# Attention scores in two sets of three banks, one maximum for both stripes, and squares of four heads at a time

## The chip, the cores and the metric

The kernel runs on one core of a Trainium2 chip. The metric is the device time of one execution in microseconds, as the median of three runs. One further execution was recorded by the hardware profiler, and all times "at" something below are microseconds from the start of that recording.

## What is computed

Two layers of a hybrid trunk over 512 latent and 256 context tokens of width 1,024. Each layer is a SwiGLU block, a mixing step and a second SwiGLU block. The mixing step projects the tokens once and feeds three groups: differential attention with 4 heads, a convolution module and Fourier mixing. The change touches the attention. Each head has two score maps (here called stripe 0 and stripe 1), both over the same values:

```python
def diff_scores_to_out(qb, k, v, lam):
    s = jnp.einsum('bhiqd,bhikd->bhiqk', qb, k, preferred_element_type=jnp.float32) * (HEAD_DIM ** -0.5)
    p = jax.nn.softmax(s, axis=-1)
    p_diff = p[:, :, 0] - lam * p[:, :, 1]
    return jnp.einsum('bhqk,bhkd->bhqd', p_diff.astype(v.dtype), v)

def diff_head_norm(o, g_subln, lam_init):
    o = rmsnorm(o, g_subln) * (1.0 - lam_init)
    return o.reshape(o.shape[0], o.shape[1], V_WIDTH)
```

Latent queries attend to all 768 tokens, context queries to the 256 context tokens. Layer 1 has no context queries, since only the latent stream is returned.

## The kernel before

The instructions of each engine are written out in order, and semaphores tie the engines together. `Plan` numbers TensorE's results (the semaphore `products`) and gives each a PSUM bank out of 8.

Attention works on units: one head and 128 queries. `units_of` lists them, for each head four latent units and in layer 0 two context units, so 24 in layer 0 and 16 in layer 1. The first two (`EARLY_UNITS`) have their scores taken during the Fourier and convolution products before; from unit 2 on, `attention` on TensorE and the loops over `i` on ScalarE and VectorE walk together. In step i:

- TensorE turns a pair of normed heads (`turn_o`, from i = 10 on in every second step), takes the scores of unit i (`score`), transposes the first three 128-column parts of unit i-2's probabilities (`turn_p(0)`, which waits for VectorE's `combine` of that unit), multiplies unit i-3's probabilities with V into bank 7, and transposes the other three parts (`turn_p(1)`). Both `turn_p` groups and `turn_o` use bank 6, so each waits until ScalarE or VectorE has emptied it.
- ScalarE copies a turned pair (`head_high`), squares one head (`square_o`, with the sum over 128 elements from its accumulator), copies the first transposes (`copy_p`), takes the exponent of stripe 0 (`exponent(i, 0)`), copies the second transposes, and takes the exponent of stripe 1.
- VectorE finishes a turned pair (`head_low`, which empties bank 6), takes the negated maxima of unit i's scores (`maximum`, one reduction for each stripe of a latent unit), combines unit i-1 (`combine`: reciprocal, ratio, one pass over 768 elements), and takes unit i-3's output out of bank 7 (`take_o`).
- GpSimd makes the scales of four heads at a time (`head_scales`), when the sums of their squares are there.

The scores of a latent unit fill two slots of two banks, 384 columns in each bank, and a context unit fills one slot, a bank for each stripe. There are three slots, banks 0 to 5. `score_slots` hands them out in turn, so a latent unit reuses the slot of the first exponent of the unit before, and waits for it.

ScalarE and VectorE also split four blocks of `w_out` (`split(("out", l, ...))`) into a high and a low part for the output projection: blocks 0, 1 and 2 in the loop, ScalarE's part in steps 4, 7 and 10, VectorE's in steps 5, 8 and 11, and block 3 after it. SP loads each following weight block when the split two blocks before is done. The products before attention go through banks 4 to 7 in turn (`place` in `Plan.mix`), and `attention` first waits until banks 4 and 5 are empty.

Of the kernel before, what the change touches and what calls it, by code (L numbers as in the profile page):

```python
# [150 lines left out]

def score_slots(l):

    out, n, busy_until = [], 0, [0, 0, 0]
    for i, (h, s, t) in enumerate(units_of(l)):
        mine = [(n + k) % 3 for k in range(2 if s == 0 else 1)]
        if i != EARLY_UNITS - 2:
            n += len(mine)
        out.append((mine, max(busy_until[x] for x in mine)))
        for k, x in enumerate(mine):  # L160
            busy_until[x] = 2 * i + (k + 1 if s == 0 else 2)
    return out


def maxima_before(l, i):

    return sum(2 if s == 0 else 1 for x in range(l) for h, s, t in units_of(x)) \
        + sum(2 if s == 0 else 1 for h, s, t in units_of(l)[:i])

# [3 lines left out]
BATCH = 4  # L173
# [37 lines left out]
class Plan:  # L211
# [189 lines left out]
    def mix(self, l):  # L401
# [33 lines left out]
        self.before_scores.append(list(self.uses))  # L435
        banks = itertools.cycle(range(4, 8))

# [70 lines left out]
def trunk(nc, a):  # L508
# [4 lines left out]
    with ctx:  # L513
# [134 lines left out]
        cvar = at("cvar", [128, 8], F, col_at + 320)  # L648
        ojunk = at("ojunk", [128, 2, 128], F, col_at + 384)
        a_lo = at("a_lo", [128, HEADS, TOK], R, E + 4 * S3)  # L650
# [65 lines left out]
        diag_ready = sem("diag_ready")  # L716
        osq_done = sem("osq_done")
        o_scaled = sem("o_scaled")
        head_hi_done = sem("head_hi_done")
        max_done = sem("max_done")  # L720
        exp_done = sem("exp_done")
        p_ready = sem("p_ready")
# [392 lines left out]
        def _(pool):  # L1115
# [104 lines left out]
        def _(pe):  # L1220
# [352 lines left out]
            def fourier(l):  # L1573
# [48 lines left out]

                for b in range(4):

                    pe.wait_ge(bank_free[b], plan.before_scores[l][b])
# [45 lines left out]
            def score(l, i):  # L1671

                h, s, t = units_of(l)[i]
                mine, need = score_slots(l)[i]
                if t == 0 and s == 0:

                    pe.wait_ge(q_ready, HEADS * l + h + 1)
                    pe.wait_ge(k_ready, HEADS * l + h + 1)
                    wait_freed(pe, ("K", l, h, 1))
                if need:  # L1680

                    pe.wait_ge(exp_done, 2 * units_before(l) + need)
                o = mix_segs(l)[s][0] + 128 * t
                if s == 0:
                    parts = [(st, 2 * mine[st] + half, 384 * half, 384) for half in range(2) for st in range(2)]
                else:
                    parts = [(st, 2 * mine[0] + st, LAT, CTX) for st in range(2)]
                for st, b, ko, n in parts:
                    r = slice(64 * st, 64 * st + 64)
                    last = mm(ps[:, b, 0:n], qT[r, h, o:o + 128], kT[r, h, ko:ko + n],  # L1690
                              start=True, stop=True, skip_group_check=True)
                last.then_inc(products, 1)
# [96 lines left out]
        def _(act):  # L1789
# [261 lines left out]
            def mix(l):  # L2051
# [44 lines left out]
                u_before = units_before(l)  # L2096
                slots = score_slots(l)

# [7 lines left out]
                def exponent(i, st):  # L2106
                    h, s, t = us[i]
                    mine = slots[i][0]
                    act.wait_ge(max_done, maxima_before(l, i) + (st + 1 if s == 0 else 1))
                    dst = e0[i % 3][:] if st == 0 else e1[i % 2][:]  # L2110
                    if s == 0:
                        dst = dst.rearrange("p (b n) -> p b n", b=2)
                        src = ps[:, 2 * mine[st]:2 * mine[st] + 2, 0:384]
                    else:
                        dst = dst[:, 0:CTX]
                        src = ps[:, 2 * mine[0] + st, 0:CTX]
                    act_fn(dst, src, ACT.Exp, bias=nb[:, i % 2, st:st + 1], scale=1.0,
                           accum_out=esum[:, i % 16, st:st + 1]).then_inc(exp_done, 1)

                def square_o(u):  # L2120

                    wait_freed(act, ("O", l, u))
                    if u_before + u >= 2:

                        act.wait_ge(osq_done, u_before + u - 1)
                    act_fn(ojunk[:, u % 2, :], onorm[:, u % 8, :], ACT.Square, accum_out=osq[:, u % 8:u % 8 + 1]).then_inc(osq_done, 1)

# [153 lines left out]
        def _(dve):  # L2281
# [503 lines left out]
            def mix(l):  # L2785
# [123 lines left out]
                def maximum(i):  # L2909
                    h, s, t = us[i]  # L2910
                    wait_products(dve, ("score", l, i))
                    p, mine = i % 2, score_slots(l)[i][0]
                    if s == 0:
                        for st in range(2):
                            dve_.reduce_max(nb[:, p, st:st + 1], ps[:, 2 * mine[st]:2 * mine[st] + 2, 0:384], AX.XY,  # L2915
                                            negate=True).then_inc(max_done, 1)
                    else:
                        dve_.reduce_max(nb[:, p, :], ps[:, 2 * mine[0]:2 * mine[0] + 2, 0:CTX], AX.X,
                                        negate=True).then_inc(max_done, 1)

# [77 lines left out]
                for i in range(EARLY_UNITS, len(us) + OT_LAG):  # L2998
# [171 lines left out]
```

## Time and profile before

| | us |
|---|---|
| median of three runs | 2636.8 (2636.55 to 2639.59) |
| profiled execution | 2638.57 |
| its span, first to last instruction | 2636.7 |
| attention loop of layer 0, first score to first product of w_out | 92.0 |
| attention loop of layer 1, the same | 69.0 |

The two loops are 6% of the span. The rest is the SwiGLU blocks and the projections, in which TensorE is busy nearly without gaps. In the rows below, PE is TensorE's matmuls, DVE VectorE, ACT ScalarE, POOL GpSimd, SPq the queue of SyncE; L1690 is line 1690 of the kernel. Where a row holds several instructions of a kind in succession, its duration runs from the first start to the last end. The bracket at a row's end is the idle time of the engine before it, and what ended it.

### The profile page before, as it was taken

The numbers are of one execution on the slowest core, as the hardware profiler recorded it, in microseconds if no ns is written. First come the engines' busy times: TensorE is split into PE (matmuls) and PEld (weight loads), VectorE is DVE, ScalarE is ACT, GpSimd is POOL, SyncE is SP. The second block draws the span as 40 slices with busy tenths as digits, with TensorE's granted clock in tenths as the row PEclk, the third lists the DMA queues.
The fourth block names the chain that finished last, engine by engine and source line by source line (L and its number), as shares of the span: only waits on it lengthen the run. The fifth ranks groups of instructions, "written<-read, shape, count | busy, mean of one in ns | idle before, by whom it ended". The sixth has DMA issues, their size and how long they took to land. (4 is left out here: it accounts for less than half of the span.)

```text
span 2636.7 us, 42699 instructions
## 1 busy us (share of the span) xinstructions
PE 2554.9 (97%) x15356; PEld 2363.0 (90%) x15356; DVE 2069.8 (79%) x3414; ACT 1012.5 (38%) x1854; POOL 163.7 (6%) x314
## 2 busy tenths in 40 slices
PE   6999999999997999999999899999998998999999
PEld 5899999988965889999999799999997866989998
DVE  5688888887958388888888888777768956688885
ACT  4333433333147333422332433234324256344443
POOL 2000000020003200000000200000002003100001
PEclk8999999999999999999999999999999999999999
DMA  8234323332111113333334123343232201223332
GB/s 295 64 120 136 116 92 114 124 104 64 55 57 49 33 56 105 117 93 115 123 103 136 48 90 119 98 130 119 91 104 72 88 24 47 79 83 109 99 101 79
DMA packets 192361, 253.97 MB, mean 96 GB/s; under 512 B 7278, under 2 KB 130268, under 8 KB 192220
## 3 DMA queue, kind: packets, MB, share of 16 engines
q1 hardware_dynamic: 192220, 252.07, 30.4%
q8 instruction: 91, 1.49, 0.2%
q14 instruction: 50, 0.41, 0.1%
HBM read 249.95 MB, written 2.10 MB: 96 GB/s over the span
## 5 line engine op out<-in xcount | busy, mean ns | idle before, releaser
L1211 PE MATMUL ps<-h_hi,w_hi 128*128 128x384 f32 (+2 forms) x2368 | 790.5, 334 | 21.9 <-DVE h_lo L2326 18.2
L1213 PE MATMUL ps<-h_hi,w_lo 128*128 128x384 f32 (+2 forms) x2368 | 785.3, 332 | 0.0
L1212 PE MATMUL ps<-h_lo,w_hi 128*128 128x384 f32 (+2 forms) x2256 | 749.3, 332 | 0.0
L1211 PEld LDWEIGHTS ps<-h_hi,w_hi 128*128 128x128 f32 x2368 | 449.3, 190 | 53.6 <-issue 22.5
L1213 PEld LDWEIGHTS ps<-h_hi,w_lo 128*128 128x128 f32 x2368 | 449.3, 190 | 20.7
L1212 PEld LDWEIGHTS ps<-h_lo,w_hi 128*128 128x128 f32 x2256 | 428.0, 190 | 19.2 <-issue 1.0
L1811 ACT ACTIVATE w_hi<-raw 128x512 fp32r<-128x512 f32 x464 | 279.7, 626 | 420.8 <-PE ps L1213 327.8
L2468 DVE TENSOR_TENSOR w_lo<-raw,w_hi 128x512 fp32r<-128x512 f32 x464 | 307.5, 684 | 14.8 <-ACT w_hi L1811 14.8
L1211 PE MATMUL ps<-t_hi_all,w_hi 128*128 128x384 f32 x864 | 292.1, 338 | 0.0
L1213 PE MATMUL ps<-t_hi_all,w_lo 128*128 128x384 f32 x864 | 292.0, 338 | 0.0
L1212 PE MATMUL ps<-t_lo_all,w_hi 128*128 128x384 f32 x864 | 291.9, 338 | 0.0
L2391 DVE SCALAR_TENSOR_TENSOR side_acc<-side_raw,ccol,side_acc 128x512 f32<-128x512 f32 x364 | 258.1, 745 | 8.5 <-DMA side_raw<-in_w_ada 8.3
L2586 DVE SCALAR_TENSOR_TENSOR xT<-ps,gate,xT 128x384 f32<-128x384 f32 (+3 forms) x400 | 180.9, 504 | 83.4 <-PE ps L1213 83.3
L1811 ACT ACTIVATE w_hi<-w_sum 128x512 fp32r<-128x512 f32 x216 | 133.4, 626 | 229.7 <-DVE w_sum L926 121.8
L1211 PE MATMUL ps<-even_hi_all,w_hi 128*128 128x384 f32 (+2 forms) x576 | 197.7, 343 | 2.2 <-DVE even_lo_all L2565 2.2
L1213 PE MATMUL ps<-even_hi_all,w_lo 128*128 128x384 f32 (+2 forms) x576 | 195.2, 339 | 0.0
L1212 PE MATMUL ps<-even_lo_all,w_hi 128*128 128x384 f32 (+2 forms) x576 | 194.4, 337 | 0.0
L1203 POOL TENSOR_TENSOR sqsum<-sqsum,sq 128x256 f32<-128x256 f32 (+1 forms) x84 | 86.9, 1038 | 1684.7 <-ACT sq L1821 1679.5
L2468 DVE TENSOR_TENSOR w_lo<-w_sum,w_hi 128x512 fp32r<-128x512 f32 x216 | 147.7, 684 | 19.6 <-ACT w_hi L1811 19.6
L1212 PEld LDWEIGHTS ps<-t_lo_all,w_hi 128*128 128x128 f32 x864 | 162.2, 188 | 0.0
L1211 PEld LDWEIGHTS ps<-t_hi_all,w_hi 128*128 128x128 f32 x864 | 162.2, 188 | 0.0
L1213 PEld LDWEIGHTS ps<-t_hi_all,w_lo 128*128 128x128 f32 x864 | 162.2, 188 | 0.0
(276 smaller groups left out, 3994.1 us busy)
## 6 DMA issues: line engine op xcount, KB each, us to landing
side_raw<-in_w_ada SPq DMA_DIRECT2D x240, 256.0 KB, 2.7
raw<-in_w_ffn_gate SPq DMA_DIRECT2D x44, 1024.0 KB, 5.4
raw<-in_w_ffn_up SPq DMA_DIRECT2D x44, 1024.0 KB, 5.4
raw<-in_w_ffn_down SPq DMA_DIRECT2D x44, 1024.0 KB, 5.0
raw<-in_w_in SPq DMA_DIRECT2D x14, 1024.0 KB, 5.3
ada_buf<-in_w_ada SPq DMA_DIRECT2D x12, 1024.0 KB, 12.4
raw<-in_w_out SPq DMA_DIRECT2D x8, 1024.0 KB, 5.7
raw<-in_w_in SPq DMA_DIRECT2D x8, 512.0 KB, 7.2
```

What stands on the lines that cost most here:

```text
L1203: nc.gpsimd.tensor_tensor(sqsum[:, o:o + n], sqsum[:, o:o + n], square_of(q, s, j), ALU.add)\
L1211: mm(out, wh, xh, start=start, stop=False, skip_group_check=reopened)
L1212: mm(out, wh, xl, start=False, stop=False, skip_group_check=reopened)
L1213: return mm(out, wl, xh, start=False, stop=stop, skip_group_check=reopened)
L1811: act_fn(ring_part(w_hi, key(g)), part_source(key(g)), ACT.Copy).then_inc(w_hi_done, 1)
L2391: ins = stt(out=side_acc[:, v, :], in0=side_raw[k % 2][:], scalar=c, in1=side_acc[:, v, :], op0=ALU.mult, op1=ALU.add)
L2468: tt(ring_part(w_lo, key(g)), part_source(key(g)), ring_part(w_hi, key(g)).bitcast(F), ALU.subtract)\
L2586: ins = stt(out=xT[:, j, o:o + n], in0=ps[:, bank_of(key(x)), at_:at_ + n], scalar=gate[:, f // 2, i, j, v:v + 1], in1=xT[:, j, o:o + n], ...
```

## The change

The scores get two sets of three banks, 0 to 2 and 3 to 5; both early units use the first set, and from unit 2 on the sets alternate. A latent unit's stripe 0 takes the first 768 columns of its set without a gap and stripe 1 the next 768, so the middle bank holds the end of one and the beginning of the other. The products are issued in a new order, and the one that writes stripe 0's part of the middle bank waits, by the new semaphore `early_keys`, for the one that writes stripe 1's part. One reduction takes both maxima. A score waits for both exponents of the last unit in its set. Squares of four heads are one ScalarE instruction, and VectorE sums them (`sum_heads`). The split of w_out's block 2 moves from the loop to after it. The products before attention go through banks 3 to 7.

```diff
+def score_sets(l):
+    out, last = [], {}
+    for i in range(len(units_of(l))):
+        mine = 0 if i < EARLY_UNITS else (i + 1) % 2
+        out.append((mine, 2 * last[mine] + 2 if mine in last else 0))
+        last[mine] = i
+    return out
...
-        banks = itertools.cycle(range(4, 8))
+        banks = itertools.cycle(range(3, 8))
...
-        ojunk = at("ojunk", [128, 2, 128], F, col_at + 384)
+        ojunk = at("ojunk", [128, BATCH, 128], F, h_lo_at + 3 * S3)
...
-                pool.wait_ge(osq_done, units_before(l) + u0 + BATCH)
+                pool.wait_ge(osq_done, units_before(l) // BATCH + b + 1)
...
-                    parts = [(st, 2 * mine[st] + half, 384 * half, 384) for half in range(2) for st in range(2)]
+                    parts = [(0, 0, 0, 0, 512), (1, 1, 256, 0, 256), (1, 2, 0, 256, 512), (0, 1, 0, 512, 256)]
...
+                    if s == 0 and (st, b) == (0, 1):
+                        pe.wait_ge(early_keys, latents_before(l, i) + 1)
...
-                for b in (4, 5):
+                for b in (3, 4, 5):
                     pe.wait_ge(bank_free[b], plan.before_att[l][b])
...
-                    act.wait_ge(max_done, maxima_before(l, i) + (st + 1 if s == 0 else 1))
+                    act.wait_ge(max_done, u_before + i + 1)
...
-                def square_o(u):
+                def square_heads(u):
+                    at_, b = (u - BATCH + 1) % 8, (u_before + u) // BATCH
                     wait_freed(act, ("O", l, u))
+                    if b:
+                        act.wait_ge(osq_done, b)
+                    act_fn(ojunk[:], onorm[:, at_:at_ + BATCH, :], ACT.Square).then_inc(heads_squared, 1)
...
-                    if 0 <= i - O_LAG - 1 < len(us):
-                        square_o(i - O_LAG - 1)
+                    if 0 < i - O_LAG <= len(us) and (i - O_LAG) % BATCH == 0:
+                        square_heads(i - O_LAG - 1)
...
-                    if i in (4, 7, 10):
-                        split(("out", l, (4, 7, 10).index(i)))
+                    if i in (4, 7):
+                        split(("out", l, (4, 7).index(i)))
+                split(("out", l, 2))
                 split(("out", l, 3))
...
-                        for st in range(2):
-                            dve_.reduce_max(nb[:, p, st:st + 1], ps[:, 2 * mine[st]:2 * mine[st] + 2, 0:384], AX.XY,
-                                            negate=True).then_inc(max_done, 1)
+                        both = pflat[:, 512 * bank:512 * bank + 2 * TOK].rearrange("p (s n) -> p s n", s=2)
...
+                    dve_.reduce_max(nb[:, p, :], both, AX.X, negate=True).then_inc(max_done, 1)
...
+                def sum_heads(u):
+                    at_ = (u - BATCH + 1) % 8
+                    dve.wait_ge(heads_squared, (u_before + u) // BATCH + 1)
+                    dve_.reduce_sum(osq[:, at_:at_ + BATCH], ojunk[:], AX.X).then_inc(osq_done, 1)
...
                         take_o(i - O_LAG)
-                    if i in (5, 8, 11):
-                        split(("out", l, (5, 8, 11).index(i)))
+                    if 0 < i - O_LAG <= len(us) and (i - O_LAG) % BATCH == 0:
+                        sum_heads(i - O_LAG - 1)
+                    if i in (5, 8):
+                        split(("out", l, (5, 8).index(i)))
+                split(("out", l, 2))
```

## Rows read from the trace of the kernel before

**Rows 1.** The page: TensorE's busy time; one kind of load, issue to landing.

```profile
PE 2554.9 (97%) x15356; PEld 2363.0 (90%) x15356; DVE 2069.8 (79%) x3414; ACT 1012.5 (38%) x1854; POOL 163.7 (6%) x314
...
raw<-in_w_ffn_gate SPq DMA_DIRECT2D x44, 1024.0 KB, 5.4
```

**Rows 2.** Stretches, both loops: length, busy time by engine PE PEld DVE ACT POOL, clock.

```profile
778.07:870.10 92.03, 73.34 (x498) 51.25 (x499) 73.31 (x139) 68.09 (x187) 28.00 (x92) 1.00 0.11 35
2155.34:2224.35 69.01, 58.80 (x412) 42.51 (x411) 58.62 (x97) 54.42 (x129) 21.69 (x56) 1.00 0.15 47
```

**Rows 3.** Waits, two rows of layer 0, two of layer 1: us, times, longest.

```profile
PE ps L1690 <- ACT e L2117: 5.5, 10, 1.3
PE ps L1525 <- ACT pT L2103: 4.6, 6, 1.7
...
PE ps L1525 <- ACT pT L2103: 3.7, 5, 1.2
PE ps L1690 <- ACT e L2117: 1.6, 4, 0.6
```

**Rows 4.** Groups by shape, layer 0's loop: busy, mean ns; idle before.

```profile
L2915 DVE TENSOR_REDUCE nb<-ps 128x1 f32<-128x768 f32 x28 | 25.5, 951 | 6.4 <-PE ps L1690 6.4
...
L2126 ACT ACTIVATE ojunk<-onorm 128x128 f32<-128x128 f32 x23 | 7.1, 309 | 2.5 <-DVE onorm L2987 2.0
...
L2918 DVE TENSOR_REDUCE nb<-ps 128x2 f32<-128x512 f32 x8 | 5.5, 686 | 2.6 <-PE ps L1690 2.6
```

**Rows 5.** Timeline of VectorE, layer 1, maxima of units 9 to 11: start, us.

```profile
2186.59 1.81 DVE L2915 TENSOR_REDUCE nb<-ps 128x1 f32<-128x768 f32 x2
...
2190.97 1.82 DVE L2915 TENSOR_REDUCE nb<-ps 128x1 f32<-128x768 f32 x2 [0.27 <-PE ps L1690]
...
2194.62 1.82 DVE L2915 TENSOR_REDUCE nb<-ps 128x1 f32<-128x768 f32 x2 [0.19 <-PE ps L1690]
```

**Rows 6.** Timeline of ScalarE, the same stretch: first exponent, then a copy.

```profile
2187.57 0.90 ACT L2117 ACTIVATE e<-ps,nb 128x768 f32<-128x768 f32 x1 [0.93 <-DVE nb L2915]
...
2188.46 0.48 ACT L2103 ACTIVATE pT<-ps 128x384 f32<-128x384 f32 x1
```

**Rows 7.** Timeline of TensorE, the same stretch: turn, score, transposes, score.

```profile
2189.00 0.44 PE L1525 MATMUL ps<-ident,onorm 128*128 128x128 f32 x2 [1.21 <-ACT pT L2103]
2189.37 1.56 PE L1690 MATMUL ps<-kT,qT 64*128 64x384 f32 x8
...
2192.58 0.49 PE L1714 MATMUL ps<-ident,e 128*128 128x128 f32 x3
2193.01 1.56 PE L1690 MATMUL ps<-kT,qT 64*128 64x384 f32 x8
```

**Rows 8.** Timeline, entry to layer 1's loop: unit 2's score; the last subtraction before.

```profile
2155.34 1.56 PE L1690 MATMUL ps<-kT,qT 64*128 64x384 f32 x8
...
2156.17 0.75 DVE L2905 SCALAR_TENSOR_TENSOR h_lo<-ps,vcol,h_hi 128x512 fp32r<-128x512 f32 x1 [0.96 <-ACT h_hi L2177]
```

**Rows 9.** Timelines of SP, VectorE, TensorE and ScalarE around layer 1's output projection.

```profile
2200.30 0.37 SPq L985 DMA_DIRECT2D raw<-in_w_ffn_gate  x1
...
2239.90 2.29 DVE L2299 TENSOR_TENSOR w_lo<-raw,w_hi 128x2048 fp32r<-128x2048 f32 x1 [1.26 <-ACT w_hi L1800]
...
2248.64 0.28 PE L1211 MATMUL ps<-h_hi,w_hi 128*128 128x256 f32 x1
...
2250.25 1.90 ACT L1800 ACTIVATE w_hi<-raw 128x2048 fp32r<-128x2048 f32 x1
```

**Rows 10.** Timeline, layer 1: the last batch's scaling on GpSimd; TensorE's last turn.

```profile
2228.89 1.76 POOL L1182 TENSOR_SCALAR onorm<-onorm,nt_y 128x128 f32<-128x128 f32 x4
...
2234.35 0.60 PE L1525 MATMUL ps<-ident,onorm 128*128 128x128 f32 x4
```

**Rows 11.** Timeline of VectorE, layer 0: maxima of units 12 and 14.

```profile
820.35 1.82 DVE L2915 TENSOR_REDUCE nb<-ps 128x1 f32<-128x768 f32 x2 [0.51 <-PE ps L1690]
...
827.76 0.95 DVE L2915 TENSOR_REDUCE nb<-ps 128x1 f32<-128x768 f32 x1
```

More of the change, by code:

```diff
@@ L149, in units_of, with latents_before @@
     return [(h, s, t) for h in range(HEADS) for s in range(len(mix_segs(l))) for t in range(mix_segs(l)[s][1] // 128)]
[L152 to L161, printed above, removed]
-    return out
-def maxima_before(l, i):
-    return sum(2 if s == 0 else 1 for x in range(l) for h, s, t in units_of(x)) \
-        + sum(2 if s == 0 else 1 for h, s, t in units_of(l)[:i])
+def score_sets(l):
[4 more added lines that the diff above has]
+        last[mine] = i
+    return out
+def latents_before(l, i):
+    return sum(s == 0 for x in range(l) for h, s, t in units_of(x)) + sum(s == 0 for h, s, t in units_of(l)[:i])
 T_LAG, O_LAG, OT_LAG = 2, 3, 9
@@ L717, in trunk @@
         osq_done = sem("osq_done")
+        heads_squared = sem("heads_squared")
         o_scaled = sem("o_scaled")
@@ L720, in trunk @@
         max_done = sem("max_done")
+        early_keys = sem("early_keys")
         exp_done = sem("exp_done")
@@ L1621, in point_wise @@
                             last.then_inc(products, 1)
-                for b in range(4):
+                for b in range(3):
                     pe.wait_ge(bank_free[b], plan.before_scores[l][b])
@@ L1673, in score @@
                 h, s, t = units_of(l)[i]
-                mine, need = score_slots(l)[i]
+                mine, need = score_sets(l)[i]
                 if t == 0 and s == 0:
@@ L1684, in score @@
                 if s == 0:
-                    parts = [(st, 2 * mine[st] + half, 384 * half, 384) for half in range(2) for st in range(2)]
+                    parts = [(0, 0, 0, 0, 512), (1, 1, 256, 0, 256), (1, 2, 0, 256, 512), (0, 1, 0, 512, 256)]
                 else:
-                    parts = [(st, 2 * mine[0] + st, LAT, CTX) for st in range(2)]
-                for st, b, ko, n in parts:
+                    parts = [(st, st, 0, LAT, CTX) for st in range(2)]
+                for st, b, at_, ko, n in parts:
                     r = slice(64 * st, 64 * st + 64)
-                    last = mm(ps[:, b, 0:n], qT[r, h, o:o + 128], kT[r, h, ko:ko + n],
+                    if s == 0 and (st, b) == (0, 1):
+                        pe.wait_ge(early_keys, latents_before(l, i) + 1)
+                    last = mm(ps[:, 3 * mine + b, at_:at_ + n], qT[r, h, o:o + 128], kT[r, h, ko:ko + n],
                               start=True, stop=True, skip_group_check=True)
+                    if s == 0 and (st, b) == (1, 1):
+                        last.then_inc(early_keys, 1)
                 last.then_inc(products, 1)
@@ L2096, in mix @@
                 u_before = units_before(l)
-                slots = score_slots(l)
+                sets = score_sets(l)
                 def copy_p(u, half):
@@ L2107, in exponent @@
                     h, s, t = us[i]
-                    mine = slots[i][0]
-                    act.wait_ge(max_done, maxima_before(l, i) + (st + 1 if s == 0 else 1))
+                    bank = 3 * sets[i][0]
+                    act.wait_ge(max_done, u_before + i + 1)
                     dst = e0[i % 3][:] if st == 0 else e1[i % 2][:]
                     if s == 0:
-                        dst = dst.rearrange("p (b n) -> p b n", b=2)
-                        src = ps[:, 2 * mine[st]:2 * mine[st] + 2, 0:384]
+                        at_ = 512 * bank + TOK * st
+                        src = pflat[:, at_:at_ + TOK]
                     else:
                         dst = dst[:, 0:CTX]
-                        src = ps[:, 2 * mine[0] + st, 0:CTX]
+                        src = ps[:, bank + st, 0:CTX]
                     act_fn(dst, src, ACT.Exp, bias=nb[:, i % 2, st:st + 1], scale=1.0,
                            accum_out=esum[:, i % 16, st:st + 1]).then_inc(exp_done, 1)
-                def square_o(u):
+                def square_heads(u):
+                    at_, b = (u - BATCH + 1) % 8, (u_before + u) // BATCH
                     wait_freed(act, ("O", l, u))
-                    if u_before + u >= 2:
-                        act.wait_ge(osq_done, u_before + u - 1)
-                    act_fn(ojunk[:, u % 2, :], onorm[:, u % 8, :], ACT.Square, accum_out=osq[:, u % 8:u % 8 + 1]).then_inc(osq_done, 1)
+                    if b:
+                        act.wait_ge(osq_done, b)
+                    act_fn(ojunk[:], onorm[:, at_:at_ + BATCH, :], ACT.Square).then_inc(heads_squared, 1)
                 def head_high(u):
@@ L2911, in maximum @@
                     wait_products(dve, ("score", l, i))
-                    p, mine = i % 2, score_slots(l)[i][0]
+                    p, bank = i % 2, 3 * score_sets(l)[i][0]
                     if s == 0:
-                        for st in range(2):
-                            dve_.reduce_max(nb[:, p, st:st + 1], ps[:, 2 * mine[st]:2 * mine[st] + 2, 0:384], AX.XY,
-                                            negate=True).then_inc(max_done, 1)
-                    else:
-                        dve_.reduce_max(nb[:, p, :], ps[:, 2 * mine[0]:2 * mine[0] + 2, 0:CTX], AX.X,
-                                        negate=True).then_inc(max_done, 1)
+                        both = pflat[:, 512 * bank:512 * bank + 2 * TOK].rearrange("p (s n) -> p s n", s=2)
+                    else:
+                        both = ps[:, bank:bank + 2, 0:CTX]
+                    dve_.reduce_max(nb[:, p, :], both, AX.X, negate=True).then_inc(max_done, 1)
                 def combine(i):
```

## The prediction

> **What bounds the kernel now.** I read the page first: TensorE is busy for 97% of the span [rows 1], so whatever the change does must show in the two stretches where TensorE waits. The table by stretches gives them: the attention loops of layer 0 and of layer 1, 92.0 and 69.0 us, in which TensorE is busy for 73.3 and 58.8 us, VectorE for 73.3 and 58.6 and ScalarE for 68.1 and 54.4, with the clock granted in full (1.00, so 2.4 GHz) [rows 2]. No engine is the bound there. Three engines pass one unit along, and the longest ring of waits sets the step. The list of waits says which waits stop TensorE: before scores, for the exponent, 5.5 us in layer 0 and 1.6 in layer 1; before the turning of head outputs, for ScalarE's copy of the probabilities, 4.6 and 3.7 us [rows 3]. The change takes away the first kind. So the question is whether the second kind grows.
>
> **The step of one unit, from the rows.** In layer 1, two steps stand side by side. The step from unit 10's maxima to unit 11's takes 3.65 us [rows 5], and in it TensorE goes from score to score in 3.64 us with no gap: score, three transposes, the product with V, three transposes [rows 7]. So an undisturbed latent unit is at TensorE's own pace already, and a score that may start earlier wins nothing. The step from unit 9's maxima to unit 10's takes 4.38 us [rows 5], because a pair of heads is turned in it. Its ring is: maximum of stripe 0 (0.98 to the exponent's start), exponent of stripe 0 (0.89), copy of the second half of the last probabilities (0.54 to the turn's start, since the turn uses the bank that this copy frees), turn (0.37), score and maximum (1.60) [rows 5 to 7]. Those five make 4.38. From unit 10 on every second step has such a turn.
>
> **The change part by part.** *One maximum for both stripes.* Two reductions of 0.95 us run 1.82 together, and one of 512 elements takes 0.69 [rows 4, 5]; (0.951-0.686)/256 is 1.03 ns an element, so 1,536 elements take 0.951+768*1.03 = 1.74 us. VectorE saves 0.08 us a unit. But ScalarE's first exponent used to start after the first reduction, 0.91 us in, and now starts after all 1.74: it comes 0.83 us later. In a step without a turn this is hidden by TensorE's 3.64; in a step with one it is in the ring, and 4.38 becomes 5.21.
>
> *Two sets of three banks.* Score i no longer waits for the first exponent of unit i-1 but for the second of unit i-2, which is one exponent earlier. The upper bound of the gain is the whole wait, 7.1 us [rows 3]. It is taken where TensorE isn't itself late: beside context units, and behind a split of w_out (1.9 us on ScalarE, 2.29 on VectorE [rows 9]).
>
> *The new order of the score's products.* Stripe 0 now has 512 and then 256 columns, stripe 1 has 256 and then 512. Eight matmuls in 1.56 us [rows 7] are two stripes side by side, and each stripe keeps its 768 columns. The fourth product waits for the second, since both write the middle bank. The second covers the first third of stripe 1 (about 0.5 us), the fourth can't start before the first ends (two thirds, about 1.0 us), so I take 0; the other end is a third of 1.56, 0.52 us a score, if products no longer overlap. A saving is excluded, as no stripe gets shorter. The Trainium skill (TensorE: Matmul & The Clock Gate, "The cost: per-tile semaphore tail") puts each added increment at 26.3 ns. No row here shows that price; by it the 28 scores in the loops would add an estimated 0.7 us, which I leave out of the sum.
>
> *Squares of four heads.* ScalarE drops 40 squares of 0.31 us with their accumulator reads [rows 4] and gets 10. From 0.31 us at 128 and 0.90 at 768 elements [rows 4, 6] one of 512 takes about 0.66. ScalarE gains some 1.3 us in four units, but it isn't the bound. VectorE gets 10 sums of 512 elements, 0.69 each by the nearest row [rows 4], with a wait; behind it stand the next unit's `head_low` and maximum. VectorE is busy for 58.6 of 69.0 us there [rows 2], and a step with a turn that grows to 5.2 us has room for a sum, so I take most of them as hidden. If all nine inside the loops were on the path they would cost 6.2 us. GpSimd's scaling starts about 0.9 us later: of the last batch it ends at 2230.65 and TensorE turns it at 2234.35 [rows 10], so 3.7 us cover it.
>
> *The third w_out split leaves the loop.* Now it is issued after the last heads, ahead of the fourth. VectorE gets its 2.29 us at about 2237, where the fourth split runs at 2239.90; TensorE doesn't need the block until 2248.6, ScalarE's later split of the gate weights is at 2250.25 [rows 9]. Passed on the way are the two residual adds on VectorE (free, as eight banks are open) and SP's load of the gate weights, which waits for this split: issued at 2200.30 today, about 2241.7 then, right ahead of the next load in SP's queue, which waits for the fourth split's end at 2242.19 [rows 9]. A load of this size lands in 5.4 us [rows 1], alone by 2247.1 and, if it shares the engines with the next one, by some 5 us later, 2 late for ScalarE's split. TensorE doesn't wait on that split at once, so I take 0 and keep 2 us for the range.
>
> *Banks 3 to 7 for the Fourier and convolution products.* In layer 0 the last of those before attention is in a bank that unit 2's score has to wait for, before and after. In layer 1 there are 11 of them; over five banks the last one falls on bank 3, which unit 2's set now needs, where over four banks it fell on 6. The score of unit 2 starts at 2155.34 and would have to wait for the subtraction that ends at 2156.92 [rows 8]: +1.6 us, with nothing else for TensorE in its queue. The moved junk buffer costs nothing; the early units keep one set and one wait, as now.
>
> **The sum.** I laid out both layers unit by unit with these steps. *Layer 1:* entry +1.6; four turns (units 10, 12, 14 and the one behind the last unit) at +0.83 make +3.3; the third split gone from VectorE -2.3; one sum of heads between the two splits that stay +0.7, the others hidden; scores ready behind those two splits, -0.55 each, -1.1. Together +2.2 us. *Layer 0:* context units relieve TensorE, so the step before a turn gets shorter (3.64 to about 3.1, a group of transposes being 0.43 [rows 7]) and the step with the turn longer: the pair of steps from 820.35 to 827.76, 7.41 us [rows 11], becomes about 7.6. Five such pairs cost +0.7; the third split, which lies in a pair of steps with ScalarE's part ahead of it, gives -1.2; the eight units before the first turn -0.2; GpSimd's later scaling at the last turns +0.2. Together -0.5 us. Both: +1.7 us. The profiled execution took 2638.57 us (span 2636.7), so 2640.3 by its own time; it lies 1.8 above the median of the three runs, 2636.8, so I put the forecast at 2636.8+1.7 = 2638.5 us.
>
> **The rivals.** *Faster:* VectorE's and ScalarE's slack lets scores run a unit ahead, so that even the turns find their bank free. For it: all three engines have 18 to 24 us of slack in layer 0 and 10 to 15 in layer 1 [rows 2]. Against it: the turn's bank hangs on an exponent that starts later, not on the score. It takes 7.1 us of waits and 2.3 of a split, pays 1.6 at the entry: -7.8, so 2629.0. *Slower, turn and sums:* the sums of heads end up in the ring too, because VectorE must get to `head_low` before the bank of the turn comes free. Then the nine sums cost 6.2 us rather than 0.7, and five turns of layer 0 the full 0.83 (4.2 instead of 0.7): +1.7+5.5+3.5 less 2.3 of slack on VectorE in the undisturbed steps, about +8.4, so 2645.2. It decides from the point where VectorE is busy for more than the 5.2 us of such a step. *Slower, products no longer overlapping:* 28 scores at up to 0.52 us, +14.6 at most on top of 1.7: about 2653. It decides if the fourth product's wait is met later than the first product's end. *Not as described:* the one reduction could cost as much as two (+0.08 us a unit back, 2.2 us), which stays in the forecast's range.
>
> **How the numbers follow.** A difference under 0.2% (5.3 us) can't be told from no change for this kernel. The forecast, 2638.5 with its own range of 2632 to 2644, has 0.58; faster at 2629 has 0.17; turn and sums 0.18; products not overlapping 0.05; 0.02 is left for others. The range goes to the rivals, 2628 to 2647, and leaves the products' case and some tails out, about 0.18. Faster by over 0.2% needs under 2631.5: 0.17. Slower needs over 2642.1: the two slower cases with a little of the forecast's upper end, 0.24. Within: 0.59.
>
> **What would show it.** One reduction of 128x2 from 1,536 elements at 1.70 to 1.78 us; score matmuls still 1.56 us from first to last; TensorE's waits for the exponent before scores near 0, and those before turns grown from 8.3 us to 11 or more; steps with a turn in layer 1 at 5.2, without at 3.64; unit 2's score of layer 1 waiting for the subtraction of bank 3; attention of layer 0 within 1.5 us of 92.0 and of layer 1 some 2 longer from its entry. I am wrong if the steps with a turn stay at 4.4 us (then it is faster), if the sums stand between a turn and the next maximum (slower), or if the time moves outside the two loops.

## The result and the profile after

The changed kernel takes 2651.64 us (median of six runs, 2649.74 to 2653.64), the kernel before 2637.72 beside it: a ratio of 1.0053, with an interval from 1.0042 to 1.0063. It is 14 us slower. The forecast of 2638.5, with a range up to 2647, was wrong. The profiled execution took 2653.64 us, with a span of 2651.8.

The two loops as stretches, with the columns of [rows 2] (length, busy time of PE, PEld, DVE, ACT, POOL, then the granted clock, where 1.00 is 2.4 GHz and 0.50 is 1.2). PEld is TensorE's loading of weights, which runs beside its matmuls.

```profile
778.25:875.64 97.39, 80.06 (x498) 57.89 (x499) 73.37 (x130) 61.06 (x146) 27.05 (x92) 0.96 0.07 22
2163.33:2238.57 75.24, 65.69 (x410) 48.54 (x411) 56.54 (x84) 47.35 (x100) 18.16 (x56) 0.95 0.09 29
```

Against [rows 2] the loops are 5.4 and 6.2 us longer. ScalarE has 7 us less to do in each, as the change meant. TensorE is busy for 6.7 and 6.9 us more, with as many matmuls, and its clock is no longer granted in full. The next table sets the stretches of each kernel's trace side by side; all kernels but the first two are the experiments further down. An entry goes from score 0 to score 2, a loop from score 2 to the first product of w_out, by their starts in the timeline; the last column counts the stretches of some 3.4 us at 1.2 GHz in the two loops.

| kernel | entry, layer 0 | loop, layer 0 | entry, layer 1 | loop, layer 1 | all else | at 1.2 GHz |
|---|---|---|---|---|---|---|
| before | 35.51 | 92.03 | 24.07 | 69.01 | 2416.1 | 0 |
| changed | 36.06 | 97.39 | 26.33 | 75.24 | 2416.8 | 4 |
| swap_products | 33.86 | 91.45 | 25.73 | 70.37 | 2414.4 | 2 |
| old_banks | 36.10 | 97.36 | 24.71 | 73.58 | 2417.0 | 3 |
| warm_turns | 34.53 | 95.07 | 26.33 | 72.33 | 2415.5 | 1 |
| late_exponent | 33.87 | 105.17 | 24.07 | 78.90 | 2415.4 | 4 |
| squares_and_split | 35.51 | 92.13 | 24.10 | 69.26 | 2415.8 | 2 |
| swap_split_inside | 35.51 | 94.38 | 25.72 | 71.95 | 2415.5 | 3 |
| swap_single_squares | 33.86 | 91.81 | 25.72 | 70.56 | 2415.3 | 2 |
| turn_inside | 33.93 | 87.74 | 24.09 | 67.00 | 2416.1 | 3 |
| turn_inside_sums | 35.55 | 88.10 | 24.09 | 66.12 | 2416.2 | 2 |
| turn_elsewhere | 35.55 | 94.43 | 24.09 | 68.61 | 2418.6 | 1 |

The spans of the first two traces differ by 15.1 us, and only 0.7 of them lie outside the loops and their entries. The list of waits of the changed kernel no longer has the waits for an exponent before scores of [rows 3]. The waits before turns have grown from 4.6 and 3.7 us to 6.4 and 6.0, and in layer 1 a score waits for bank 3's subtraction. The rows below are one of layer 0 and two of layer 1:

```profile
PE ps L1523 <- ACT pT L2106: 6.4, 7, 2.2
...
PE ps L1523 <- ACT pT L2106: 6.0, 5, 2.0
...
PE ps L1691 <- DVE h_lo L2909: 1.6, 1, 1.6
```

The groups by shape of layer 0's loop, as in [rows 4]: the one maximum takes 1.755 us, the sum of four heads 0.675, their squares 0.628. The second row below was not expected: the score's loading of weights idles for 6.5 us, and what ends that is a product of the same line.

```profile
L2921 DVE TENSOR_REDUCE nb<-ps 128x2 f32<-128x1536 f32 x14 | 24.6, 1755 | 7.0 <-PE ps L1691 7.0
...
L1691 PEld LDWEIGHTS ps<-kT,qT 64*128 64x128 f32 x144 | 16.1, 187 | 12.3 <-PE ps L1691 6.5 <-issue 3.0 <-DVE h_lo L2909 1.5
...
L2995 DVE TENSOR_REDUCE osq<-ojunk 128x4 f32<-128x512 f32 x5 | 3.4, 675 | 0.0
L2129 ACT ACTIVATE ojunk<-onorm 128x512 f32<-128x512 f32 x5 | 3.1, 628 | 0.0
```

The timeline of layer 1, from one score to the next but one, answers [rows 5 to 7]:

```profile
2187.60 1.89 PE L1691 MATMUL ps<-kT,qT 64*128 64x512 f32 x8
...
2188.80 0.29 PEld L1691 LDWEIGHTS ps<-kT,qT 64*128 64x128 f32 x2 [0.46 <-PE ps L1691]
2189.43 0.55 PE L1717 MATMUL ps<-ident,e 128*128 128x128 f32 x3
...
2195.05 1.75 DVE L2921 TENSOR_REDUCE nb<-ps 128x2 f32<-128x1536 f32 x1
...
2196.83 0.90 ACT L2120 ACTIVATE e<-ps,nb 128x768 f32<-128x768 f32 x1 [1.75 <-DVE nb L2921]
2197.72 0.48 ACT L2106 ACTIVATE pT<-ps 128x384 f32<-128x384 f32 x1
...
2198.26 0.44 PE L1523 MATMUL ps<-ident,onorm 128*128 128x128 f32 x2 [2.04 <-ACT pT L2106]
2198.62 3.09 PE L1691 MATMUL ps<-kT,qT 64*128 64x512 f32 x8
```

A score lasts 1.89 us where it lasted 1.56 [rows 7]. Its last two loads of weights (the fourth product's, which waits for `early_keys`) come only 1.20 us after its start, and the next transposes follow when it ends: 0.33 us more. Behind a maximum, the exponent comes 1.78 us after the maximum's start, and the turn 3.21 after it, as the prediction's ring has it. TensorE stands for 2.04 us until that turn. The score behind it, at 2198.62, takes 3.09 us, for it runs at half the clock, as a row for each microsecond shows:

```profile
2197.00:2198.00 1.00, 0.00 (x0) 0.00 (x0) 0.96 (x2) 1.00 (x3) 0.91 (x2) 1.00 1.07 382
2198.00:2199.00 1.00, 0.74 (x5) 0.55 (x7) 0.43 (x2) 1.00 (x4) 0.80 (x3) 0.97 1.09 387
2199.00:2200.00 1.00, 1.00 (x5) 0.61 (x2) 0.48 (x1) 0.45 (x2) 0.00 (x0) 0.50 0.44 135
2200.00:2201.00 1.00, 1.00 (x4) 0.50 (x2) 0.00 (x0) 0.00 (x0) 0.00 (x0) 0.50 0.00 0
...
2202.00:2203.00 1.00, 1.00 (x9) 1.00 (x8) 1.00 (x1) 0.45 (x1) 0.00 (x0) 0.82 0.00 0
```

So three suspects stand: the products, which wait for each other; the late first exponent; and the clock.

### The profile page after: what moved, and what is told of

The parts are those of the page before. It is cut to its first block and busy times, and to the rows that moved or that the text cites. A ratio compares the mean times of both kernels' runs of the same rounds, so it can differ in the third digit from the quotient of the medians.

```text
span 2651.8 us, 42569 instructions
## 1 busy us (share of the span) xinstructions
PE 2571.5 (97%) x15356; PEld 2379.5 (90%) x15356; DVE 2074.2 (78%) x3392; ACT 1003.6 (38%) x1784; POOL 159.9 (6%) x314
```

## The experiments

### The products in another order

```diff
-parts = [(0, 0, 0, 0, 512), (1, 1, 256, 0, 256), (1, 2, 0, 256, 512), (0, 1, 0, 512, 256)]
+parts = [(1, 1, 256, 0, 256), (0, 0, 0, 0, 512), (1, 2, 0, 256, 512), (0, 1, 0, 512, 256)]
```

> The changed kernel with its first two score products exchanged, so that the one whose end the fourth waits for (256 columns) is issued first and the one of 512 columns second. Theory P (the increment of the 256-column product comes only when the 512-column product issued before it has ended, so the fourth product's weights are loaded late): the wait is met early, the score goes from 1.89 us back to about 1.56, the steps without a turn from 3.97 to 3.64 us, and the kernel gains 28 x 0.33 = up to 9 us, to about 2643. Theory Q (the two row groups simply share a bank badly, or a wait in the middle costs this much wherever it stands): the score stays at 1.8 to 1.9 us and the time within 2 us of 2651.6. Theory E (the late first exponent makes nearly all of the loss): the score may shorten, but the time gains under 3 us, because the steps with a turn hang on the exponent.

It takes 2639.52 us: 1.0009 of the kernel before, with an interval from 0.9999 to 1.0018. By the two ratios the exchange of two lines is worth 0.0044, or 11.6 us. The score is back at 1.56 us, the step without a turn at 3.63 and the one with a turn at 5.20 (TensorE's timeline in layer 1):

```profile
2196.11 1.56 PE L1691 MATMUL ps<-kT,qT 64*128 64x256 f32 x8
...
2199.74 1.56 PE L1691 MATMUL ps<-kT,qT 64*128 64x256 f32 x8
...
2204.57 0.44 PE L1523 MATMUL ps<-ident,onorm 128*128 128x128 f32 x2 [1.12 <-ACT pT L2106]
2204.94 1.55 PE L1691 MATMUL ps<-kT,qT 64*128 64x256 f32 x7
```

In the view of the score's line, the changed kernel has the row below; with the products exchanged there is no such row.

```profile
  PE ps L1691: 15.3, 32
```

Theory P holds, and Q and E fall. The gain is 2.6 us more than P's 9. The 0.33 us are paid in all 32 latent scores (10.6 us; the four in the entries count as well, 11.71 us between two of them becoming 12.04), and two of the four stretches at 1.2 GHz are gone from the trace.

### When the increments arrive

```diff
+if s == 0 and (st, b) == (0, 0):
+    last.then_inc(first_keys, 1)
...
+dve.wait_ge(early_keys, latents_before(l, i) + 1)
+dve_.memset(probe[:, 0:1], 0.0)
+dve.wait_ge(first_keys, latents_before(l, i) + 1)
+dve_.memset(probe[:, 1:2], 0.0)
 wait_products(dve, ("score", l, i))
```

> The changed kernel, where VectorE, ahead of each latent maximum, writes one scratch column as soon as the second product's increment (256 columns) comes, and another one at the first product's increment (512 columns): their starts show when the increments arrive. Theory P (increments come in the order of issue, so the second one waits for the first product's end): both writes follow each other within 0.15 us, about 1.1 to 1.25 us after the score's start. Theory D (an increment simply takes some 0.5 us after its product's end): the first write at about 1.2 us, the second one some 0.4 us later, at 1.6. Theory Q (the wait is met early, and something else holds the fourth product): first write at 0.7 to 0.9 us.

> The same two scratch writes in the kernel with the first two products exchanged, so the product of 256 columns is issued first. Theory P: first write 0.6 to 0.75 us after the score's start, second one at about 1.1 to 1.25. Theory D: first write at about 1.0, second one at about 1.6. In both cases the fourth product isn't held, and the score stays near 1.56 us.

The timeline at the first score of layer 1, where VectorE has nothing else to do; first the changed order, then the exchanged one:

```profile
2136.74 1.92 PE L1693 MATMUL ps<-kT,qT 64*128 64x512 f32 x8
...
2137.96 0.29 PEld L1693 LDWEIGHTS ps<-kT,qT 64*128 64x128 f32 x2 [0.49 <-PE ps L1693]
2137.97 0.06 DVE L2921 MEMSET probe<- 128x1 f32 x1 [14.61 <-PE ps L1693]
2137.98 0.06 DVE L2923 MEMSET probe<- 128x1 f32 x1
```

```profile
2128.65 1.56 PE L1693 MATMUL ps<-kT,qT 64*128 64x256 f32 x8
...
2129.41 0.06 DVE L2921 MEMSET probe<- 128x1 f32 x1 [14.16 <-PE ps L1693]
2129.85 0.06 DVE L2923 MEMSET probe<- 128x1 f32 x1 [0.37 <-PE ps L1693]
```

Issued second, the product of 256 columns reports 1.23 us after the score's start, together with the one of 512 columns (1.24). Issued first, it reports after 0.76, and the one of 512 after 1.20. A constant delay (theory D) would put 0.4 us between the two reports in the changed order, where there is 0.01. The two increments come in the order of issue, though the two products run in different rows of the array. The Trainium skill (TensorE: Matmul & The Clock Gate, Part 3, "The mechanism") says that matmuls end in the order of their issue even where they overlap; the probes agree, 1.23 and 1.24 us. So `early_keys` can't be met before the 512 columns are through. Only then are the fourth product's weights loaded, 0.29 us that otherwise lie beside the products. With the probes one execution of each kernel took 2651.22 and 2638.84 us, within the ranges of the kernels without them.

### TensorE kept at work before a turn

```diff
 if pair_turned(l, i) is not None:
+    pe.wait_ge(exp_done, 2 * (u_before + min(i - 1, len(us))))
+    for k in range(8):
+        nc.tensor.transpose(ps[:, 3 * ((i + 1) % 2) + 2, 128 * (k % 4):128 * (k % 4) + 128], ident[:], ident[:])
     turn_o(l, pair_turned(l, i))
```

> The changed kernel, with eight transposes of the identity (about 1.4 us) into the next score's free set ahead of each turn of heads inside the loops: TensorE has work in most of the 2 us for which it waits there. Theory C (the stretches at 1.2 GHz, 3.4 us each, four of them in the two loops, follow from TensorE's long waits before turns, and each costs up to 1.7 us): they vanish from the loops and the kernel gains 4 to 7 us, to 2645 to 2648. If these stretches lie beside other engines' waits anyway: the clock goes to 1.00 in the loops, and the gain is under 1.5. If the added work delays the turns: up to 3 us slower.

2647.83 us, 1.0043 (1.0029 to 1.0057); against the changed kernel's 1.0053 (1.0042 to 1.0063) that is 2.6 us less by the ratios and 3.8 by the medians, with intervals that overlap, so the times alone show no gain. In the traces, the kernel with work that nobody needs has loops 2.3 and 2.9 us shorter, and three of the four stretches at 1.2 GHz are gone. Layer 1's loop has its full clock, in the stretches first, then in TensorE's timeline of its turn:

```profile
775.79:870.86 95.07, 84.84 (x570) 64.20 (x571) 73.27 (x129) 60.76 (x146) 26.70 (x91) 0.98 0.07 23
2157.33:2229.66 72.33, 66.86 (x450) 50.65 (x451) 56.54 (x84) 47.23 (x100) 18.16 (x56) 1.00 0.09 30
```

```profile
2190.05 1.04 PE L1707 MATMUL ps<-ident 128*128 128x128 f32 x8
2192.25 0.44 PE L1523 MATMUL ps<-ident,onorm 128*128 128x128 f32 x2 [1.16 <-ACT pT L2109]
2192.62 1.89 PE L1691 MATMUL ps<-kT,qT 64*128 64x512 f32 x8
```

The turn comes no sooner, but the score behind it takes 1.89 us rather than 3.09. The traces' 5.2 us for three stretches, 1.7 each, are what theory C gives; the medians, 3.8, stay just under it. But one trace doesn't show that the transposes kept the clock up. In old_banks (below), which adds no work, TensorE waits for the same 2.04 us before the same turn, and the score behind it takes 1.89 us too:

```profile
2196.86 0.44 PE L1523 MATMUL ps<-ident,onorm 128*128 128x128 f32 x2 [2.04 <-ACT pT L2106]
2197.23 1.89 PE L1691 MATMUL ps<-kT,qT 64*128 64x512 f32 x8
```

What speaks for theory C is the mean granted clock listed with each whole execution: 0.992 to 0.995 in the five of warm_turns, 0.990 to 0.993 in the six of the changed kernel. Where it is the same, the times agree as far as there are executions to compare: 2651.34 us against 2649.74 to 2651.76 at 0.992, and 2649.60 against 2650.37 at 0.993. So what warm_turns gains, it gains with the clock; that long waits before turns lower it isn't shown.

The same price stands in the entry of layer 0, where TensorE is the bound: the same products from score 1 to score 2, once in the kernel before, which had a stretch at 1.2 GHz there, and once with the products exchanged, which had none. They differ by 1.66 us:

```profile
754.26:778.07 23.81, 22.41 (x82) 13.23 (x81) 10.62 (x26) 13.20 (x25) 5.68 (x17) 0.93 0.00 0
```

```profile
752.50:774.65 22.15, 20.69 (x81) 13.07 (x81) 10.55 (x25) 13.09 (x25) 5.72 (x17) 1.00 0.00 0
```

### The late first exponent alone

```diff
-act.wait_ge(max_done, maxima_before(l, i) + (st + 1 if s == 0 else 1))
+act.wait_ge(max_done, maxima_before(l, i + 1))
```

> The kernel before, whose first exponent of a latent unit waits for both maxima; nothing else is changed. Only the late exponent of the change is left, with the old products, banks, squares and splits. Theory E (the late exponent is the main cost, with the stretches at the lower clock that its longer waits bring): 2637.7 plus 9 or more, with granted clocks under 1.00 in the loops. Theory P (the products are the main cost): plus 3 to 5 us, that is 4 turns of layer 1 at 0.83 and about 1 us in layer 0, and the clock stays at 1.00.

2661.15 us, 1.0092 (1.0076 to 1.0107): 24 us slower than the kernel before, and some 10 slower than the whole change. Theory P's 3 to 5 us are far off. Theory E's figure is met (9 or more, with stretches at the lower clock), but not by the turns that it had in mind. With the old slots it is not the turns that pay most but the scores: in the list of waits (layer 0, then layer 1) those before scores go from 5.5 and 1.6 us [rows 3] to

```profile
PE ps L1690 <- ACT e L2117: 13.0, 10, 2.1
...
PE ps L1690 <- ACT e L2117: 8.4, 10, 1.8
```

since a score there reuses the slot of the exponent that has become late, and most steps last 4.51 us instead of 3.64. In the changed kernel no score waits for an exponent, so this run doesn't measure what the late exponent costs there. It shows that with the old slots one maximum for both stripes would cost far more than it does with the two sets.

### The banks of the products before attention

```diff
-banks = itertools.cycle(range(3, 8))
+banks = itertools.cycle(range(4, 8))
```

> The changed kernel, with the Fourier and convolution products again in banks 4 to 7. If the entry of layer 1 is lengthened by unit 2's score waiting for the subtraction of bank 3, the stretch from score 0 to score 2 there falls from 26.3 to about 24.1 us and the kernel gains 1.6 to 2.3 us. If the score of unit 2 would be late anyway, it gains under 0.5.

The entry of layer 1 shrinks from 26.33 to 24.71 us, by 1.62. Timeline of the last subtractions and of unit 2's score, the changed kernel first:

```profile
2162.53 0.75 DVE L2909 SCALAR_TENSOR_TENSOR h_lo<-ps,vcol,h_hi 128x512 fp32r<-128x512 f32 x1 [0.96 <-ACT h_hi L2180]
2163.33 0.52 PEld L1691 LDWEIGHTS ps<-kT,qT 64*128 64x128 f32 x5 [2.39 <-DVE h_lo L2909]
```

```profile
2161.95 0.70 PE L1691 MATMUL ps<-kT,qT 64*128 64x512 f32 x3
2162.05 0.69 ACT L2180 ACTIVATE h_hi<-ps,vcol 128x512 fp32r<-128x512 f32 x1 [1.03 <-PE ps L1617]
```

With banks 4 to 7 the score starts before ScalarE has even begun the last step of these products. The time, 2650.34 us, is 1.3 below the changed kernel's median, but the intervals (1.0032 to 1.0060 here) overlap; the verdict rests on the trace.

### Squares and split, in the kernel before and in the changed one

The edit in the kernel before brings `square_heads`, `sum_heads` and the moved split, as in the diff of the change. In the two others the first two products are exchanged and one of these parts is undone.

> The kernel before with the squares of four heads and their sums on VectorE and with the third w_out split behind the loop; scores, maxima, products and banks as before. If most sums are hidden, as the prediction took it: minus 2 to minus 4 us (the split's 2.3 and 1.2, less 0.7). If the sums stand in the ring of the turns: plus 1 to plus 4 us. If the moved split is late for what comes behind the loop, the loops get shorter and the stretch behind them longer by as much.

> The changed kernel with its first two products exchanged (2639.5) and with ScalarE's squares of single heads as before, so without VectorE's sums. If most sums are hidden (the prediction took one of 0.7 us in layer 1, and the rest as covered): the same within 1.5 us. If the sums stand behind turns, so that nine of them cost up to 6.2 us: 2634 to 2636. If ScalarE's larger load counts: slower by 1 to 3 us.

> The changed kernel with its first two products exchanged and with the third w_out split back inside the loop. As the prediction has it, the move is worth 2.3 us in layer 1 and 1.2 in layer 0: 2643. If the split only takes the place of other waits, or what it frees is given back behind the loop: 2639 to 2640.5.

In the kernel before both parts together give no change of the time, where 2 to 4 us less were expected: 2637.68 us, 1.0003 (0.9994 to 1.0012). The step of the third split gets shorter (5.62 to 4.65 us in layer 1, 5.07 to 3.82 in layer 0), but the loops don't, and each has a stretch at 1.2 GHz that it did not have:

```profile
776.96:869.10 92.14, 74.43 (x499) 52.20 (x499) 73.80 (x143) 61.98 (x146) 27.41 (x90) 0.98 0.07 24
2154.09:2223.36 69.27, 60.18 (x412) 44.08 (x411) 58.00 (x99) 50.32 (x101) 18.30 (x56) 0.98 0.10 31
```

The clocks listed for the executions agree: at 0.994 this kernel took 2636.46 to 2637.08 us (four executions), the kernel before 2637.17 to 2639.82, so some 1.5 us are gained that a lower clock gives back.

Without the sums, the kernel with exchanged products takes 2641.37 us, 1.0014 (1.0005 to 1.0023) against 1.0009: 1.3 us more by the ratios, with intervals that overlap. So the sums cost nothing that shows. With the split back in the loop it takes 2644.88 us, 1.0029 (1.0018 to 1.0041), 5.3 us more by the ratios; the loops of its trace are 2.9 and 1.6 longer, with three stretches at 1.2 GHz instead of two. In this kernel the move is worth about what the prediction gave it, 3.5 us, or more: at the same listed clock, 0.992, it is 4.6 us in the mean (2644.7 against 2640.1). How much of the stretches at 1.2 GHz is due to the split these runs don't show.

### A turn that doesn't wait for the late exponent

What is left of the late exponent is the ring through bank 6: the turn waits for the copy that empties this bank, and the copy stands behind the late exponent. The next kernels have the products exchanged and banks 4 to 7, and move the turn to bank 7:

```diff
-self.slot(("OT", l, pair_turned(l, i)), 6)
+self.slot(("OT", l, pair_turned(l, i)), 7)
...
+if pair_turned(l, i + 1) is not None:
+    head_high(pair_turned(l, i + 1))
 if i < len(us):
     exponent(i, 1)
...
+if 0 <= i - O_LAG < len(us):
+    take_o(i - O_LAG)
 if 1 <= i <= len(us):
     combine(i - 1)
-if 0 <= i - O_LAG < len(us):
-    take_o(i - O_LAG)
```

> The changed kernel with the products exchanged, banks 4 to 7 for the Fourier and convolution products, and the turn of heads taken out of the ring of the late exponent: it goes to the head's bank 7, which VectorE's copy of a head frees (now ahead of the combination), and ScalarE's part of it comes ahead of the second exponent. If the ring behind a turn is what the late first exponent lengthens: the steps with a turn go from 5.19 to about 4.6 us, 12 of them, the entry of layer 1 gives 1.6, and the time is 2630 to 2634, under the kernel before. If VectorE's part of the turn holds the next maximum instead: steps of 5.2 or more, and the time is 2636 to 2640.

2643.13 us, 1.0017 (1.0008 to 1.0026): a miss. The steps with a turn did fall, from 5.19 to 4.26 us, further than expected. But behind the last score of layer 0, where only context units are left, TensorE now waits for the combination that has moved back behind the copy, 2.9 us in three waits (list of waits of that stretch):

```profile
PE ps L1717 <- DVE e L2931: 2.9, 3, 1.4
```

The end of that loop lasts 12.5 us from the last score, where the kernel before has 8.8. A part of it is the clock, which is at 1.2 GHz from about 870 to 877 us, across the loop's end at 871.54. So the next two kernels make the move only for turns that stand among scores (`i + 1 < len(us)`); the second one also has the squares of single heads.

> As turn_elsewhere, but only the turns that stand among scores use bank 7, and VectorE copies a head ahead of the combination only in the step before such a turn; behind the last score all is as in the changed kernel. The long end of layer 0 (12.5 us from the last score, where the kernel before has 8.8) goes, and with it the 3.5 us behind that loop: 2634 to 2637. If that end wasn't due to the moved copy: 2641 or more.

> As turn_inside_sums, with the squares of single heads on ScalarE instead of the sums on VectorE. If the sums lengthen every second step behind a turn by 0.3 us there: 1 to 2.5 us under turn_inside_sums, so 2632 to 2635, under the kernel before. If ScalarE's squares lengthen the turn's own path: the same or slower than turn_inside_sums.

2631.63 and 2630.72 us, both 0.9977 of the kernel before (0.9967 to 0.9987 and 0.9968 to 0.9986). This beats both kernels, by 6 to 7 us and by 20. The two don't differ beyond their intervals, so the expected gain from leaving the sums out isn't shown. In turn_inside a step with a turn lasts 4.14 us from score to score, and the next one, without a turn, 3.64:

```profile
2185.14 1.56 PE L1691 MATMUL ps<-kT,qT 64*128 64x256 f32 x8
...
2188.56 0.29 DVE L2991 COPY onorm<-ps 128x128 f32<-128x128 f32 x1
...
2188.91 0.44 PE L1523 MATMUL ps<-ident,onorm 128*128 128x128 f32 x2
...
2189.28 1.56 PE L1691 MATMUL ps<-kT,qT 64*128 64x256 f32 x8
2189.44 0.48 ACT L2106 ACTIVATE pT<-ps 128x384 f32<-128x384 f32 x1
...
2192.92 1.56 PE L1691 MATMUL ps<-kT,qT 64*128 64x256 f32 x8
```

The turn (2188.91) now starts before the copy that it used to wait for (2189.44).

## Why the prediction was wrong

**The step that failed** is the new order of the products. The prediction had both facts that matter, that the fourth product waits for the second and that it can't start before the first has ended, and gave the upper end of the price, 0.52 us a score. It then took 0, because the second product's columns are through after a third of the score. It read the wait as one for those columns. What ends the wait is the increment, and the probes show that it comes with the first product's, at 1.23 us. And it took the start of the fourth product for its first column, where a load of weights stands ahead of it that a wait no longer lets run early. The price is 0.33 us in each of 32 scores, 10.6 us in all. The rival that has the products no longer overlapping names just this, with its deciding point (the wait met later than the first product's end) and 2653 us. Its chance of 0.05, and with it the end of the range at 2647, was set by the value taken and not by the bounds of an operation that no row shows. That its 2653 us lies so near the measured 2651.64 is luck: it has 0.52 us a score, where 0.33 was measured, and nothing for the clock.

**What the sum lacked** is the clock. The prediction read it as 1.00 in both loops [rows 2] and held it there, while its own steps let TensorE wait some 0.8 us longer before turns. In the changed kernel's trace the clock was halved in four stretches of the loops; the loops of warm_turns, with three of them gone, are 2.3 and 2.9 us shorter. The clocks listed for the executions part the two causes, to about 2 us, for they have three decimals, and a step of 0.001 goes with 1 to 2 us in the kernel before. At 0.993 the changed kernel took 2650.4 us (one execution), the kernel with exchanged products 2639.75 in the mean (four), the kernel before 2639.6 (eight, beside the experiments). At 0.992 it is 2651.2 (four) against 2640.1 (two). So at the same clock the order of the products is worth 10.6 and 11.1 us, as its 32 scores give, and in the net it is all that keeps the changed kernel behind the one before. The other 3 us of the 14 go with the lower clock: 0.990 to 0.993, where the kernel before has 0.993 to 0.997.

**What held**, as the kernel with exchanged products shows: it is the forecast's kernel, and lies at 1.0009 (0.9999 to 1.0018), so 2.4 us above the kernel before and not clear of no change, where the forecast has 1.7. The agreement is partly luck: at the same listed clock the two take the same (2639.75 and 2639.6 us at 0.993, 2638.3 both at 0.994), so the 2.4 us go with the clock. Step by step:

- One maximum: 1.74 us predicted, 1.755 measured. Steps with a turn: 5.21 predicted, 5.19 to 5.20 measured there and 5.5 in the changed kernel, whose score is 0.33 longer. But the growth is mostly 0.54 us and not 0.83: where no split is in the way, a step with a turn in squares_and_split's layer 1 lasts 4.66 us. The 4.38 that the prediction started from was a step shortened at its start, since unit 9's maximum came 2.51 us after its score (2184.08) and not 1.60. Waits before turns: 11 or more predicted, 12.4 measured in the changed kernel, 11.6 with the products exchanged.
- Two sets: the waits before scores are gone, as predicted.
- Unit 2's score in layer 1: +1.6 predicted; 1.66 (25.73 against 24.07), and 1.62 by old_banks.
- Loops without the entry: -0.5 and +0.6 predicted, -0.6 and +1.4 measured. That they agree so well is partly luck: there are two stretches at 1.2 GHz among them, some 3 us that the prediction lacks, and the growth at the turns is smaller than the sum has it.
- The sums are hidden, and SP's later load of the gate weights costs nothing: all else is 2414 to 2417 us in every kernel of the table but turn_elsewhere, whose stretch at 1.2 GHz runs on behind the loop.
- Increments: by the Trainium skill (TensorE: Matmul & The Clock Gate, "The cost: per-tile semaphore tail") the added ones would take an estimated 0.7 us. With the products exchanged they are all still there, and the score lasts 1.56 us as before. No such tail is seen.

**What stays open.** Why the clock falls where it does. Each kernel has one trace, and where a stretch at 1.2 GHz falls differs between executions: old_banks lost one in layer 1 (2.04 us of waiting, in both) that the edit has no part in, and its loop there is 1.66 us shorter. turn_inside, the fastest kernel, has three stretches too, though none of its waits before turns is longer than 1.24 us. So the longer waits before turns aren't shown to be what lowered the clock of the changed kernel.

## What to carry to other kernels

In this kernel a wait between two matmuls of the same queue was priced by what was issued ahead of the one that it waits for. Issue that one first, and check in the view of waits that the engine doesn't wait for itself. Where an edit adds an operation that no row shows and its bounds reach over the whole forecast, the range has to take in both bounds. And times that differ by a few microseconds are compared among executions of the same granted clock first: what is left is the edit's own, and the rest came with the clock.

## What was not expected of the hardware

- The increments of two matmul products in different rows of the array came in the order of issue: a product of 256 columns reported at 1.23 us behind one of 512 (1.24), and at 0.76 ahead of it.
- The granted clock fell to 1.2 GHz behind a wait of 2.04 us (2196.22 to 2198.26 in the changed kernel), and for some 3.4 us. Yet it stayed at 2.4 GHz behind the same wait in old_banks (to 2196.86) and behind one of 2.14 us with the products exchanged (to 2186.91). Single waits of 1.12 us before a turn (to 2204.57 there) left it up; two waits of 1.11 and 1.33 us, with a turn of 0.44 us between them (to 2228.23 and 2230.00 in the changed kernel), came with a fall, while waits of 1.12 and 1.33 us in the same place of turn_inside_sums (to 2208.07 and 2209.84) didn't. So the length of the last wait alone doesn't tell.
